# Looking up an expert's room, tile and first row in tables made ahead of the router's result

**Profile.** How to read it: one execution, slowest core, us unless ns; L and a number is a source line. 1 busy time by engine, 2 the same in 40 slices (tenths; PEclk the granted TensorE clock), 3 DMA queues, 4 the chain that set the end, 5 groups by cost and what they waited for, 6 DMA issues and landing times.

```text
span 1307.4 us, 14186 instructions
## 1 busy us (share of the span) xinstructions
PE 1077.5 (82%) x5532; PEld 612.5 (47%) x5532; DVE 513.3 (39%) x1069; ACT 346.7 (27%) x691; POOL 99.9 (8%) x160
## 2 busy tenths in 40 slices
PE   2799999977899599999787369999678498889993
PEld 0387885642346255553332158886435233333331
DVE  2553466654545524330000283466553601211122
ACT  2242227554012023330000263326531100000001
POOL 1100013100101200000000200001000110000000
PEclk9899999988897699999899669999878689999997
DMA  9961329038416799999999561009225199999990
GB/s 324 387 203 65 129 90 313 19 129 287 168 77 224 276 418 386 356 346 420 429 428 424 189 254 49 1 3 350 83 97 208 67 394 428 426 427 427 428 409 34
DMA packets 72810, 332.49 MB, mean 254 GB/s; under 512 B 8052, under 2 KB 10131, under 8 KB 60444
## 3 DMA queue, kind: packets, MB, share of 16 engines
q1 hardware_dynamic: 57888, 284.71, 55.3%
q0 software_dynamic: 13984, 43.90, 9.5%
q10 hardware_dynamic: 864, 2.87, 0.6%
HBM read 321.34 MB, written 17.85 MB: 259 GB/s over the span
## 4 chain that ended last, share of the span: by engine, by line
PE 56%; DMA 21%; DVE 12%; ACT 4%; issue 3%; SPq 2%; POOL 0%; DVEq 0%; POOLq 0%; ACTq 0%
DMA sb_ring<-in_w_exp 19%; PE ps L910 15%; PE ps L839 6%; PE ps L678 5%; PE ps L680 5%; PE ps L679 5%; DVE sb_r L1509 4%; SPq L531 2%; PE ps L744 2%; PE ps L716 2%; DVE sb_z L1509 2%; PE ps L647 2%; PE ps L731 2%; DMA sb_ring<-in_w_ada 2%; PE ps L951 1%
## 5 line engine op out<-in xcount | busy, mean ns | idle before, releaser
L910 PE MATMUL ps<-sb_ring,sb_z 128*32 128x512 f32 (+2 forms) x1344 | 282.5, 620 | 34.1 <-DMA sb_ring<-in_w_exp 29.5
L910 PEld LDWEIGHTS ps<-sb_ring,sb_z 128*32 128x32 f32 (+2 forms) x1344 | 104.1, 137 | 196.6 <-issue 196.2
L678 PE MATMUL ps<-sb_win_hi,sb_h_hi 128*128 128x512 f32 (+3 forms) x368 | 139.9, 380 | 15.3 <-DVE sb_win_lo L1509 13.2
L679 PE MATMUL ps<-sb_win_lo,sb_h_hi 128*128 128x512 f32 (+3 forms) x368 | 138.7, 377 | 0.0
L680 PE MATMUL ps<-sb_win_hi,sb_h_lo 128*128 128x512 f32 (+3 forms) x368 | 138.3, 376 | 0.0
L1509 DVE TENSOR_TENSOR sb_win_lo<-sb_ring,sb_win_hi 128x512 fp32r<-128x512 f32 (+1 forms) x112 | 73.0, 672 | 113.5 <-ACT sb_win_hi L1188 113.4
L951 PE MATMUL ps<-sb_ring,sb_r 128*32 128x512 f32 (+1 forms) x576 | 100.9, 633 | 16.6 <-DMA sb_ring<-in_w_exp 15.9
L1188 ACT ACTIVATE sb_win_hi<-sb_ring 128x512 fp32r<-128x512 f32 (+1 forms) x112 | 67.3, 615 | 136.3 <-PE ps L680 135.9
L839 PE MATMUL ps<-sb_ring,sb_transposed 128*128 128x512 f32 x192 | 86.3, 606 | 7.9 <-DVE sb_r L1509 7.4
L678 PEld LDWEIGHTS ps<-sb_win_hi,sb_h_hi 128*128 128x128 f32 x368 | 70.6, 192 | 30.9 <-issue 13.8
L623 PE MATMUL ps<-sb_ring,sb_c_col 128*32 128x512 f32 x384 | 59.1, 715 | 29.8 <-DMA sb_ring<-in_w_ada 28.4
(11 more groups left out here) (224 smaller groups left out, 1337.3 us busy)
## 6 DMA issues: line engine op xcount, KB each, us to landing
sb_ring<-in_w_exp SPq DMA_DIRECT2D x96, 2048.0 KB, 17.3
sb_ring<-in_w_ada SPq DMA_DIRECT2D x24, 2048.0 KB, 14.6
sb_ring<-in_w_in SPq DMA_DIRECT2D x10, 2048.0 KB, 20.3
sb_ring<-in_w_out SPq DMA_DIRECT2D x4, 2048.0 KB, 13.8
y_scratch<-in_zeros POOLq DMA_DIRECT2D x11, 512.0 KB, 16.1
y_scratch<-sb_z POOLq DMA_DIRECT2D x11, 512.0 KB, 10.5
sb_z<-mod_scratch POOLq DMA_DIRECT2D x10, 512.0 KB, 5.4
sb_ring<-in_w_in SPq DMA_DIRECT2D x2, 1536.0 KB, 6.9
```

Source lines behind the costliest of these rows:

```text
L678: mm(o, x_hi, w_hi[:, lo:hi], start=(k == 0), stop=False)
L679: mm(o, x_hi, w_lo[:, lo:hi], start=False, stop=False)
L910: last = mm(ps[at, m, :], xgT[n % 2][:, k, at], ring[:, blocks[half] % RING, k * F:(k + 1) * F], start=(k == 0), stop=(k == KD - 1))
```

**Timings so far.**

| | before |
|---|---|
| time, median of 3 runs | 1306.39 us |
| lowest, highest | 1306.37, 1307.86 us |
| the profiled execution | 1309.19 us, its span 1307.4 us |
| TensorE matmul busy | 1077.5 us (82%) |
| VectorE busy | 513.3 us (39%), 1069 instructions |
| the chain that ended last, by engine | PE 56%, DMA 21%, DVE 12%, ACT 4%, issue 3% |
| mean granted TensorE clock | 0.912 of full speed |

**Computes.**

```python
def _moe(h, w_router, b_router, w1, w3, w2):
    ...
    logits = jnp.einsum('btd,de->bte', h, w_router).astype(jnp.float32) + b_router.astype(jnp.float32)
    probs = jax.nn.softmax(logits, axis=-1)
    ...
    cand = (pg * gsel[..., None]).reshape(probs.shape)
    w, idx = lax.top_k(cand, TOP_K)
    w = w / w.sum(-1, keepdims=True)
    gates = (jax.nn.one_hot(idx, N_EXPERTS, dtype=jnp.float32) * w[..., None]).sum(-2).astype(h.dtype)
    out = jnp.zeros_like(h)
    for e in range(N_EXPERTS):
        act = jax.nn.silu(h @ w1[e]) * (h @ w3[e])
        out = out + gates[..., e:e + 1] * (act @ w2[e])
    return out
```

**Patch.** Before, the room of all 16 places, and later the room, tile and first row of each use's place, were computed by chains of comparisons and multiply-adds on 16, 8 or 4 elements, after the counts had come. Now `place_table` computes room, tile and first row for all 16 possible places as one table of 3 x 16 elements, ahead of the wait for the router's matmuls. After the counts, a place is compared with 0 to 15, the matches are multiplied with the table, and a reduction over the 16 gives the values: once for the 16 experts' rooms (three operations on 256 elements), once for the three attributes of all uses (one operation on 16 elements a use and two on 48).

```diff
--- before.py
+++ after.py
@@ -1800,6 +1800,43 @@
                     tt(X[:, t, cols], X[:, t, cols], tmp, ALU.add).then_inc(x_upd, 1)
                 dve.wait_ge(x_upd, 2 * (NT * l + t) + 2)
 
+            def scalar(o, x, a, op0, b=None, op1=None):
+                link(V.tensor_scalar(o, x, a, b, op0) if op1 is None else V.tensor_scalar(o, x, a, b, op0, op1))
+                return o
+
+            def fused(o, x, a, y, op0, op1):
+                link(V.scalar_tensor_tensor(out=o, in0=x, scalar=a, in1=y, op0=op0, op1=op1))
+                return o
+
+            def place_table(l, new):
+
+                table = new(3 * N_EXP)
+                room, tile, row0 = (table[:, i * N_EXP:(i + 1) * N_EXP] for i in range(3))
+                at_least = new(N_EXP)
+                if l == 0:
+                    scalar(room, up, 8.0, ALU.is_lt, 64.0, ALU.mult)
+                    for edge in (3.0, 14.0):
+                        fused(room, scalar(at_least, up, edge, ALU.is_ge), -32.0, room, ALU.mult, ALU.add)
+                    fused(room, scalar(at_least, up, 5.0, ALU.is_ge), 32.0, room, ALU.mult, ALU.add)
+                    scalar(tile, up, -1.0, ALU.mult, 21.0, ALU.add)
+                    link(tt(tile, tile, up, ALU.min))
+                    for edge, add in ((3.0, 3.0), (5.0, -5.0), (8.0, 2.0)):
+                        fused(tile, scalar(at_least, up, edge, ALU.is_ge), add, tile, ALU.mult, ALU.add)
+                    scalar(row0, up, 11.0, ALU.is_ge, 64.0, ALU.mult)
+                    fused(row0, scalar(at_least, up, 14.0, ALU.is_ge), 32.0, row0, ALU.mult, ALU.add)
+                else:
+                    scalar(room, up, 5.0, ALU.is_lt, 32.0, ALU.mult)
+                    fused(room, scalar(at_least, up, 2.0, ALU.is_lt), -32.0, room, ALU.mult, ALU.add)
+                    scalar(at_least, up, 13.0, ALU.is_ge, 32.0, ALU.mult)
+                    link(tt(room, room, at_least, ALU.subtract))
+                    scalar(tile, up, -1.0, ALU.mult, 16.0, ALU.add)
+                    fused(tile, up, -1.0, tile, ALU.add, ALU.min)
+                    scalar(tile, tile, 0.0, ALU.max)
+                    scalar(row0, up, 9.0, ALU.is_ge, 64.0, ALU.mult)
+                    link(tt(row0, row0, at_least, ALU.add))
+                    fused(row0, scalar(at_least, up, 1.0, ALU.is_equal), 64.0, row0, ALU.mult, ALU.add)
+                return table
+
             def routing(l):
                 nq = q_tiles(l)
                 w = nq * N_EXP
@@ -1837,6 +1874,7 @@
                 square = [P, N_EXP, N_EXP]
                 link(tt(by(before, N_EXP), up.unsqueeze(1).to_broadcast(square), up.unsqueeze(2).to_broadcast(square), ALU.is_lt))
                 link(V.memset(rtmp[:, w:w + N_EXP], 0.0))
+                table = place_table(l, new)
                 dve.wait_ge(rt_mm, l + 1)
                 p = rtmp[:, 0:w]
                 link(tt(by(p, N_EXP), ps[:, 1, 0:w].rearrange("p (n e) -> p n e", e=N_EXP),
@@ -1873,9 +1911,9 @@
                 link(V.reciprocal(s2, s2))
                 link(tt(rw[:, 0:nq, 0], m1, s2, ALU.mult))
                 link(tt(rw[:, 0:nq, 1], m2, s2, ALU.mult))
-                return onehot, before, new, by, reduce
-
-            def slot_numbers(l, onehot, before, new, by, reduce):
+                return onehot, before, table, new, by, reduce
+
+            def slot_numbers(l, onehot, before, table, new, by, reduce):
 
                 nq, slot_tiles = q_tiles(l), SLOT_T[l]
                 w, uses = nq * N_EXP, 2 * nq
@@ -1883,14 +1921,6 @@
                 dve.wait_ge(rank_mm, l + 1)
                 count = ps[:, 7, w:w + N_EXP]
 
-                def scalar(o, x, a, op0, b=None, op1=None):
-                    link(V.tensor_scalar(o, x, a, b, op0) if op1 is None else V.tensor_scalar(o, x, a, b, op0, op1))
-                    return o
-
-                def fused(o, x, a, y, op0, op1):
-                    link(V.scalar_tensor_tensor(out=o, in0=x, scalar=a, in1=y, op0=op0, op1=op1))
-                    return o
-
                 def steps(x, c, scale):
 
                     o = new(c * 4)
@@ -1905,24 +1935,11 @@
                 place, base = attr[:, 0:N_EXP], attr[:, N_EXP:]
                 link(V.tensor_reduce(place, by(prod, N_EXP), X_AXIS, ALU.add))
 
-                def room(pl):
-
-                    c = pl.shape[1]
-                    if l == 0:
-                        more = scalar(new(c), pl, 8.0, ALU.is_lt, 64.0, ALU.mult)
-                        t = new(c)
-                        for edge in (3.0, 14.0):
-                            fused(more, scalar(t, pl, edge, ALU.is_ge), -32.0, more, ALU.mult, ALU.add)
-                        fused(more, scalar(t, pl, 5.0, ALU.is_ge), 32.0, more, ALU.mult, ALU.add)
-                        return more, None
-                    last = scalar(new(c), pl, 13.0, ALU.is_ge, 32.0, ALU.mult)
-                    wide = scalar(new(c), pl, 5.0, ALU.is_lt, 32.0, ALU.mult)
-                    first = scalar(new(c), pl, 2.0, ALU.is_lt, 32.0, ALU.mult)
-                    link(tt(wide, wide, last, ALU.subtract))
-                    link(tt(wide, wide, first, ALU.subtract))
-                    return wide, last
-
-                left, _ = room(place)
+                at_place = by(new(N_EXP * N_EXP), N_EXP)
+                link(tt(at_place, place.unsqueeze(2).to_broadcast(square), up.unsqueeze(1).to_broadcast(square), ALU.is_equal))
+                link(tt(at_place, at_place, table[:, 0:N_EXP].unsqueeze(1).to_broadcast(square), ALU.mult))
+                left = new(N_EXP)
+                link(V.tensor_reduce(left, at_place, X_AXIS, ALU.add))
                 left = fused(left, count, -65.0, left, ALU.add, ALU.subtract)
                 tiles_of = steps(left, N_EXP, 1.0 / P)
                 link(tt(by(prod, N_EXP), by(before, N_EXP), tiles_of.unsqueeze(1).to_broadcast(square), ALU.mult))
@@ -1939,24 +1956,16 @@
                 values = reduce(picked, N_EXP, ALU.add)
                 pl, base_at = values[:, 0:uses], values[:, uses:]
 
-                lane, tile, row0 = new(uses), new(uses), new(uses)
-                more, last = room(pl)
-                if l == 0:
-                    scalar(tile, pl, -1.0, ALU.mult, 21.0, ALU.add)
-                    link(tt(tile, tile, pl, ALU.min))
-                    at_least = new(uses)
-                    for edge, add in ((3.0, 3.0), (5.0, -5.0), (8.0, 2.0)):
-                        fused(tile, scalar(at_least, pl, edge, ALU.is_ge), add, tile, ALU.mult, ALU.add)
-                    scalar(row0, pl, 11.0, ALU.is_ge, 64.0, ALU.mult)
-                    fused(row0, scalar(at_least, pl, 14.0, ALU.is_ge), 32.0, row0, ALU.mult, ALU.add)
-                else:
-                    scalar(tile, pl, -1.0, ALU.mult, 16.0, ALU.add)
-                    fused(tile, pl, -1.0, tile, ALU.add, ALU.min)
-                    scalar(tile, tile, 0.0, ALU.max)
-                    scalar(row0, pl, 9.0, ALU.is_ge, 64.0, ALU.mult)
-                    link(tt(row0, row0, last, ALU.add))
-                    scalar(last, pl, 1.0, ALU.is_equal)
-                    fused(row0, last, 64.0, row0, ALU.mult, ALU.add)
+                lane = new(uses)
+                use_at = new(uses * N_EXP)
+                link(tt(by(use_at, N_EXP), pl.unsqueeze(2).to_broadcast([P, uses, N_EXP]),
+                        up.unsqueeze(1).to_broadcast([P, uses, N_EXP]), ALU.is_equal))
+                looked = new(3 * uses * N_EXP)
+                link(tt(looked.rearrange("p (a n e) -> p a n e", a=3, e=N_EXP),
+                        by(use_at, N_EXP).unsqueeze(1).to_broadcast([P, 3, uses, N_EXP]),
+                        by(table, N_EXP).unsqueeze(2).to_broadcast([P, 3, uses, N_EXP]), ALU.mult))
+                of_use = reduce(looked, N_EXP, ALU.add)
+                more, tile, row0 = (of_use[:, i * uses:(i + 1) * uses] for i in range(3))
                 beyond = fused(new(uses), rank, -64.0, more, ALU.add, ALU.subtract)
                 turns = steps(beyond, uses, 1.0 / P)
                 over = scalar(new(uses), beyond, 0.0, ALU.is_ge)
```

**Outcome.** About level: a run takes 0.34% less time than it did.

The changed kernel takes 1303.62 us (median of 16 runs, 1301.96 to 1307.19) where the kernel before, run beside it, takes 1307.61 us (16 runs, 1305.58 to 1311.29). The ratio is 0.9966, with a 95% interval from 0.9957 to 0.9975: by the ratio 4.4 us less, and at least 3.3 and at most 5.6.

The account below looks back on a forecast made before the run. The prediction took VectorE's serial chain in each layer, for which the rest of the kernel waits, as the bound. It summed 3.35 us of chain and 1.5 us of clock to 4.85 us, predicting 1301.7 us, from 1300.6 to 1303.9.

Parts of the forecast that it names:

- 3.35 us of VectorE's work: VectorE's chain after the counts, both layers: lookups replacing small operations shorten it by 3.35 us together.
- The prices: VectorE operations, start to start: 0.21 us for a small one, 0.45 us for one of 256 elements.
- The tables cost nothing where they stand: Ahead of the router's result: 18 and 12 small operations, 3.7 and 2.5 us, fit into an idle 5.54 us.
- The clock: Layer 0's slot matmuls, starting about 2.3 us earlier, take some 2.1 instead of 3.62 us; seven chances in ten.
- What follows shifts along: Behind the slots: gathers wait for the slots, layer 1's weight stream restarts after the expert order, so both move along.
- The forecast's other side: Strongest not-faster case: clock falls anyway, weight stream takes back a third of the rest; 1304.2 us; within 0.2% given 0.15.

**Why the prediction was right.**

The prediction said 1301.7 us from 1306.39, 4.7 us less and clearly faster; measured were 1303.62 beside 1307.61 us, by the ratio 4.4 us less (3.3 to 5.6). Its time is 1.9 us below the measured one, which lies near the upper end of its range (1300.6 to 1303.9); 1.2 us of that are the kernel before itself, which took 1307.61 us over 16 runs and 1306.39 us over the first three. Its terms, 3.35 us of VectorE's work and 1.5 us of the clock, add up to 4.85 us, a little more than the 4.7 us that its time stands for; the stretches measured in the traces give 3.33 and 1.40 us.

**The main cause: work was taken off a serial chain of VectorE for which the whole kernel waits, and in layer 0 the shorter wait also keeps TensorE's clock up.** From the counts of tokens per expert to the slot matmuls (line 876, which make the token lists) layer 0 took 13.62 us before and 11.35 us after (2.27 less), layer 1 11.47 and 10.41 us (1.06 less). In layer 0 the 16 slot matmuls then took 1.96 in place of 3.60 us; layer 1's took 1.91 us in both, at the lower clock. From the counts to the first transposes of gathered rows (line 884) both layers together are 4.7 us shorter, and the measured 4.4 us agree.

**The prices.** It priced an operation of VectorE by its width, 0.21 us from start to start for a small one and 0.45 us for 256 elements, and extended that to 384 elements. The two lookups of layer 0, for the experts' rooms and for the uses' attributes, took 1.38 and 1.50 us (forecast 1.36 and about 1.5), those of layer 1 1.37 and 1.04 us (1.36 and 1.05). The first lookup by itself brings nothing: it replaces 1.47 us in layer 0 and 1.05 us in layer 1, 0.2 us less than it takes in both together. The second brings all that VectorE gains, since 18 or 12 small operations give way to three. The Trainium skill, page VectorE: DVE Perf Modes, section on the TRN2 errata, says that each operation pays a fixed time besides its elements, and gives (N + 151) / 0.96 ns for an addition of N fp32 elements; an estimate by it is 174, 424 and 557 ns for 16, 256 and 384. The trace agrees, with 0.17, 0.42 and 0.56 us from the start of an operation to its end.

**The tables cost nothing where they stand.** It put their 18 and 12 operations into a VectorE that waited 5.54 us for the router. They took 3.72 us in layer 0 and ended 1.79 us before that result; in layer 1 they ended 3.05 us before it. With the same tables made after the counts, and not one instruction more, the kernel took 1312.93 us beside 1307.5 of the kernel before, 5.1 us slower (3.3 to 6.9); the stretches from the counts to the gathered rows are 3.2 us longer in its trace, and the rest is not explained. So what pays is that the making of the tables stands off the chain, and not fewer operations: the instruction counts before and after are the same, and VectorE is busy 2.8 us longer after.

**The clock.** It said that TensorE's granted clock falls just ahead of layer 0's slot matmuls, and that these, 2.3 us earlier, would still find it high, with seven chances in ten. In the trace of before the clock stood at 1.00 until about 435 us, while TensorE had been idle from 432 us on, and the slot matmuls began at 436.11 at half of it; after, they began 1.84 us after the last matmul, at 1.00. Of the 1.64 us that they became shorter, 1.39 us are left at the first transposes of gathered rows, where 1.5 us were forecast. That the term is worth its time by itself was shown without any lookup: the kernel before, with four unread matmuls in layer 0 and five in layer 1 that keep TensorE busy for a part of this wait, took 1304.81 beside 1307.66 us, 2.9 us less (0.8 to 4.8), where the slot matmuls of both layers became 2.5 us shorter.

**What follows shifts along.** It took every microsecond won ahead of the experts as won at the end. With only layer 0 changed, the kernel took 1305.44 beside 1307.5 us, 2.5 us less (0.8 to 4.1), where the stretches ahead of the experts were 3.6 us shorter. The interval is too wide to tell whether a part is lost there, and the traces don't settle it: up to its last matmuls, which wait for weights, layer 0's expert stage was 2.2 us longer in that trace than in the trace of before, but 1.0 us longer with the whole change and 1.5 us with the late tables, where it began later. The forecast's other side, in which the clock falls and the weight stream takes back a third, is not what the whole change showed: the clock stayed up in layer 0, 4.4 of 4.7 us arrived, and two thirds of these (3.2 us) lie just outside the interval. That layer 1's 1.06 us arrive is not shown by itself: the intervals of the whole change and of layer 0 alone overlap, and in the changed kernel's trace layer 1 takes 285.6 us from its counts to the end (284.5 before), with 2.0 us of slower expert matmuls in it.

**What to carry to other kernels.**

A chain of small dependent operations is priced by its number of operations, a lookup by its width: 18 operations on eight elements (3.7 us) were worth replacing by three on 128 to 384 (1.5 us), seven on 16 elements (1.5 us) by three on 256 (1.4 us) hardly. A table of all possible values pays only where another wait already hides its making; the same tables made behind the counts, some 20 us later in layer 0, turned the gain into a loss. And look at what TensorE does in the wait that you shorten: matmuls behind it may run at double speed, and unread matmuls can have that effect by themselves, if they end before the wait does (an fp32 matmul of 128x512 was two instructions here).

**What was not expected of the hardware.**

After the same idle time TensorE's clock may stay or fall. The last expert tile of layer 1 begins after 2.7 us of idle TensorE in every trace; TensorE's timeline of the kernel before, then of the changed one:

```profile
1265.41 7.09 PE L910 MATMUL ps<-sb_ring,sb_z 128*64 128x512 f32 x32 [2.71 <-DMA sb_ring<-in_w_exp]
```

```profile
1257.43 8.55 PE L910 MATMUL ps<-sb_ring,sb_z 128*64 128x512 f32 x32 [2.71 <-DMA sb_ring<-in_w_exp]
```

The granted clock over these stretches is 1.00 before and 0.82 after; it stood at 0.50 when the slower ones began. Over the traces of six kernels the same 32 matmuls after the same idle took 7.09 us three times and 8.55 to 8.67 us three times. The Trainium skill, page TensorE: Matmul & The Clock Gate, Part 1, calls "run-variable" how many slow matmuls one kernel has at its start. No run here shows that for one kernel, as each was traced once; these rows show it for one stretch of six kernels that differ only far ahead of it. So the clock term is no sure gain: slot matmuls that began 1.50 to 2.13 us after TensorE's last matmul found the clock high in four cases of four, those that began 4.11 us and more after it found it low (0.50). Single executions of one kernel lay up to 10.5 us apart here, and a difference of one and a half microseconds in one trace says little, unless it is taken from the stretch that was changed.
